# A fused attention and feed-forward trunk on eight cores: values taken in absorbed form from turned tokens

**Profile.** One profiled execution on the slowest core, in us unless ns is written; L12 is line 12 of the kernel. 1 busy time (PEld: TensorE's weight loads), 2 busy tenths in 40 slices (PEclk: granted clock), 3 DMA queues, 4 the chain that ended last, 5 costly groups with the idle time before them and its releaser, 6 DMA issues.

```text
span 1198.7 us, 16265 instructions; the slowest of 8 cores (1180.0 to 1198.7 us)
## 1 busy us (share of the span) xinstructions
PE 1065.1 (89%) x5608; PEld 745.5 (62%) x5608; DVE 699.0 (58%) x931; ACT 470.8 (39%) x626; POOL 51.8 (4%) x98
## 2 busy tenths in 40 slices
PE   3488879899999899999987888979999999999976
PEld 0166657678888799999984546645555555553312
DVE  2444446864665756575463335878988889880001
ACT  2322233323223222122313025758778787860000
POOL 3000001000000001010010000000000000000000
PEclk9588988898988888888987997889989999998998
DMA  9999858798587699998249416989999999999995
GB/s 270 337 283 316 293 208 265 275 303 297 189 284 281 236 324 305 283 330 285 84 118 319 163 71 224 337 300 323 323 330 333 326 331 332 335 329 335 335 327 215
DMA packets 85148, 334.26 MB, mean 279 GB/s; under 512 B 9415, under 2 KB 13335, under 8 KB 76617
## 3 DMA queue, kind: packets, MB, share of 16 engines
q1 hardware_dynamic: 66861, 242.90, 60.7%
q0 software_dynamic: 12688, 82.47, 20.7%
q10 hardware_dynamic: 5520, 7.87, 1.8%
HBM read 324.79 MB, written 8.41 MB: 278 GB/s over the span
## 4 chain that ended last, share of the span: by engine, by line
PE 68%; DVE 12%; DMA 7%; issue 5%; ACT 4%; SPq 3%; DVEq 0%; ACTq 0%; POOLq 0%
PE ps L944 19%; PE ps L741 14%; PE ps L705 8%; PE ps L610 5%; PE ps L991 4%; PE ps L706 4%; PE ps L716 4%; DVE ffn_work L1616 3%; PE ps L612 2%; ACT ffn_work L1007 2%; DVE weight_low L1579 2%; PE ps L566 2%; DMA normed<-in_xT 2%; DMA spare_ring<-in_stream 2%; SPq L464 1%
## 5 line engine op out<-in xcount | busy, mean ns | idle before, releaser
L1006 ACT ACTIVATE projection_high<-weight_ring 128x1024 fp32r<-128x1024 f32 x78 | 81.3, 1056 | 214.0 <-PE ps L741 98.5
L1351 DVE TENSOR_TENSOR projection_low<-weight_ring,projection_high 128x1024 fp32r<-128x1024 f32 x78 | 94.0, 1222 | 120.9 <-ACT projection_high L1006 120.7
L944 PE MATMUL ps<-weight_high,ffn_in_high 128*66 128x512 f32 x352 | 144.9, 412 | 18.4 <-DVE weight_low L1579 11.8
L741 PE MATMUL ps<-projection_high,normed_high 128*128 128x256 f32 x480 | 143.2, 298 | 3.9 <-DVE key_stage L1396 3.9
L944 PE MATMUL ps<-weight_low,ffn_in_high 128*66 128x512 f32 x352 | 143.4, 407 | 0.0
L944 PE MATMUL ps<-weight_high,ffn_in_low 128*66 128x512 f32 x352 | 143.3, 407 | 0.0
L741 PE MATMUL ps<-projection_low,normed_high 128*128 128x256 f32 x480 | 142.8, 297 | 0.0
L741 PE MATMUL ps<-projection_high,normed_low 128*128 128x256 f32 x480 | 142.7, 297 | 0.0
L1579 DVE TENSOR_TENSOR weight_low<-late_ring,weight_high 128x1024 fp32r<-128x1024 f32 x87 | 104.4, 1221 | 16.2 <-ACT weight_high L1006 15.4
L741 PEld LDWEIGHTS ps<-projection_high,normed_high 128*128 128x128 f32 x480 | 100.7, 210 | 6.3 <-issue 5.1
L741 PEld LDWEIGHTS ps<-projection_low,normed_high 128*128 128x128 f32 x480 | 100.7, 210 | 0.5
(11 more groups left out here) (289 smaller groups left out, 1908.7 us busy)
## 6 DMA issues: line engine op xcount, KB each, us to landing
weight_ring<-in_stream SPq DMA_DIRECT2D x173, 512.0 KB, 8.9
late_ring<-in_stream SPq DMA_DIRECT2D x123, 512.0 KB, 8.9
ada_ring<-in_ada_rest POOLq DMA_DIRECT2D x43, 1024.0 KB, 8.3
spare_ring<-in_stream SPq DMA_DIRECT2D x57, 512.0 KB, 9.2
ada_third<-in_ada_rest POOLq DMA_DIRECT2D x21, 1024.0 KB, 9.4
probs_ring<-in_stream SPq DMA_DIRECT2D x39, 512.0 KB, 9.3
hidden_ring<-in_stream SPq DMA_DIRECT2D x26, 512.0 KB, 9.9
head_ring<-in_stream SPq DMA_DIRECT2D x20, 512.0 KB, 12.0
```

The lines of the kernel that those rows point to most:

```text
L741: ins = mm(ps[:, b + i // 2, (i % 2) * VW:(i % 2 + 1) * VW], xt[:, k, c0:c0 + P], wt[:, kk, :], start=(k == 0 and n == 0 and i % 2 == 0), ...
L944: ins = mm(ps[0:EXT, u % 2, :], t[:, k, :], w[:, kk, :], start=(k == 0 and i == 0), stop=(k == KT - 1 and i == 2))
L1006: return nc.scalar.activation(to, frm, func, scale=scale, **more)
L1351: tt(p_lo[:, g % SPLIT_B, :], raw(g), p_hi[:, g % SPLIT_B, :].bitcast(F32), ALU.subtract).then_inc(pl_ok, 1)
```

**Old kernel.**

| what | before |
|---|---|
| time, median of 3 runs (lowest to highest) | 1179.27 us (1178.99 to 1188.21) |
| profiled execution, slowest core | 1198.7 us (cores: 1180.0 to 1198.7) |
| TensorE busy | 1065.1 us, 89% |
| VectorE busy | 699.0 us, 58% |
| ScalarE busy | 470.8 us, 39% |
| moved by DMA | 334.26 MB, mean 279 GB/s |

**Reference program.**

```python
hn = rmsnorm(tokens, g1) * (1 + scale1) + shift1     # 512 latent and 256 context tokens, 2048 wide
p  = hn @ w_in                                       # all queries, keys, values, gates
# latent attention, 6 heads; values are c_kv @ w_uv
# bidirectional mLSTM, 4 heads of 192: weights(q, k, decays) @ v_ml,  v_ml = hn @ w_in[:, v_ml]  (768 columns)
# neighbourhood attention, 4 heads of 128: softmax(q k + bias) @ v_na, v_na = hn @ w_in[:, v_na] (512 columns)
h = x + gate1 * (concat(mla, mlstm * sigmoid(o), na) @ w_out)
h = h + gate2 * conv_ffn(rmsnorm(h, g2) * (1 + scale2) + shift2)
out = rmsnorm(h, gf)
# shift1 ... gate2 = silu(c) @ ada_w + ada_b, ada_w is 2048 x 12288
```

**Patch.** The value slots are gone. The attention weights of a group of four heads, 264 columns (`GROUP`), are multiplied with the normed tokens first, and the result, 2048 features by 264, with the value weights: (weights x tokens) x value weights in place of weights x (tokens x value weights). For this the tokens are needed with tokens on partitions: `turn_tokens` multiplies both halves by a rounded identity, and ScalarE and VectorE copy the sums out. `mix_tokens` and `mix_values` then run through 16 feature tiles for the neighbourhood heads and 16 for the mLSTM, in plain float32, the second one step behind the first. The order of units becomes neighbourhood, mLSTM, latent; the mLSTM's and the latent heads' queries, scores and turns are placed between the 32 steps. The value weights, the same bytes as before, come as they are used by ScalarE's queue, and no values are stored and read back. Of the 64 pieces of `ada_w`, 40 are summed by the end of the projection stage and 24 during attention. The rows of `w_out` are put in the new order of heads.

```diff
 def projection_slots():
-    slots, own, wide = [], 0, 0
-    for kind, first, units, parts in (("shared", FIRST_T, SHARED, SH_Q), ("value", 0, N_VAL, VA_Q)):
-        for a in range(first, units):
-            for j in range(parts):
-                for _ in range(2 if wide < UQ else 1):
-                    if own < OWN_U * UQ:
-                        u, q = divmod(own, UQ)
-                        slots.append(("own", u, q, q == UQ - 1))
-                        own += 1
-                slots.append((kind, a, j, j == parts - 1))
-                wide += 1
+    slots, own = [], 0
+    for wide in range(WIDE_SLOTS):
+        if wide < WIDE_SLOTS - SH_Q:
+            for _ in range(3 - wide % 2):
+                u, q = divmod(own, UQ)
+                slots.append(("own", u, q, q == UQ - 1))
+                own += 1
+        a, j = divmod(wide, SH_Q)
+        slots.append(("shared", FIRST_T + a, j, j == SH_Q - 1))
+    assert own == OWN_U * UQ
     return slots
...
-FREE_STEPS = [n for n, (kind, a, j, last) in enumerate(PROJ) if (kind, a) != ("value", N_VAL - 1) and not (kind == "shared" and last and a >= S_MK)]
 ADA_FIRST = 4
-ADA_AT = [n for n, (kind, a, j, last) in enumerate(PROJ) if kind != "own" and (kind, a) != ("value", N_VAL - 1)
-          for _ in range(2 if n in FREE_STEPS else 1)][0:ADA2 - ADA_FIRST]
-assert ADA_FIRST + len(ADA_AT) == ADA2
+ADA_AT = [n for n, slot in enumerate(PROJ) if slot[0] == "shared" for _ in range(2)]
+ADA_MID = ADA_FIRST + len(ADA_AT)
...
-UNITS = [("ml", h) for h in range(ML_H)] + [("mla", h) for h in range(PACKS)] + [("na", h) for h in range(NA_H)]
+UNITS = [("na", h) for h in range(NA_H)] + [("ml", h) for h in range(ML_H)] + [("mla", h) for h in range(PACKS)]
+U_ML, U_MLA = NA_H, NA_H + ML_H
+GROUP = NA_H * EXT
+assert NA_H == ML_H
+NA_SLOTS = KT // KQ
+def values_used(c):
+    return KQ * (c + 1) if c < NA_SLOTS else KT + c - NA_SLOTS + 1
+def value_before(c):
+    if c < NA_SLOTS + 2:
+        return c - 2
+    return c - RING_V if c >= NA_SLOTS + RING_V else NA_SLOTS - 1
+ML_SCORES, SUMS_TURN, SUMS_PICK = (1, 8, 10, 12), 4, 6
+ML_TURNS = (9, 11, 13, 15)
+Q_AT, NA_OUT_AT, QA_AT, KVT_AT, PACK_AT, Z_AT, HEADS_AT = KT, KT + 1, KT + 2, KT + 3, KT + 5, KT + 11, KT + 13
...
+            for n in range(LATE):
+                if n == 0:
+                    sp.wait_ge(qa_done, 1)
+                elif LATE_H <= n < LATE_H + LATE_A or n >= LATE_H + LATE_A + LATE_L + 1:
+                    s = n - LATE_H - (0 if n < LATE_H + LATE_A else LATE_L + 1)
+                    last_k = min(KT, -(-(s + 1) * SLOT // COLS))
+                    sp.wait_ge(tok_done, KT + last_k)
+                elif n == LATE_H + LATE_A:
+                    sp.wait_ge(ada_ok, ADA2)
+                elif n == LATE_H + LATE_A + 1:
+                    sp.wait_ge(s_done, U)
+                    sp.wait_ge(kvt_done, 3)
+                sp.dma_start(slot(T_OUT + n), A["stream"][T_OUT + n]).then_inc(loaded(T_OUT + n)[0], 16)
...
-                    w = [t.rearrange("p (k c) -> p k c", c=VW) for t in w]
-                    for kk in range(VA_K):
-                        k = VA_K * j + kk
-                        for i in range(KEYT):
-                            c0 = i * P if i < LATT else C_CTX + (i - LATT) * P
-                            for n, (xt, wt) in enumerate(parts((x_hi, x_lo), w)):
-                                ins = mm(ps[:, b + i // 2, (i % 2) * VW:(i % 2 + 1) * VW], xt[:, k, c0:c0 + P], wt[:, kk, :],
-                                         start=(k == 0 and n == 0 and i % 2 == 0), stop=(k == KT - 1 and n == 2),
-                                         skip_group_check=True)
...
+            def turn_tokens(k):
...
+                for i in range(KEYT):
+                    c0 = i * P if i < LATT else C_CTX + (i - LATT) * P
+                    to = ps[:, b + i // 4, i % 4 * P:(i % 4 + 1) * P]
+                    mm(to, x_hi[:, k, c0:c0 + P], ident_r[:, :], start=True, stop=False)
+                    ins = mm(to, x_lo[:, k, c0:c0 + P], ident_r[:, :], start=False, stop=True)
+                ins.then_inc(xt_done, 1)
...
+            def mix_tokens(n):
+                g, k = divmod(n, KT)
+                if n == 0:
+                    pe.wait_ge(t_ok, NA_H)
+                    pe.wait_ge(xt_act, KT // 2)
+                    pe.wait_ge(xt_dve, KT // 2)
+                if n == KT:
+                    pe.wait_ge(t_ok, U_MLA)
+                if n >= 2:
+                    pe.wait_ge(tok_ok, n - 1)
+                for i in range(KEYT):
+                    ins = mm(ps[:, 4 + n % 2, 0:GROUP], hn[:, k, i * P:(i + 1) * P], heads_turned[g][:, i, :], start=(i == 0), stop=(i == KEYT - 1))
+                ins.then_inc(tok_done, 1)
+            def mix_values(n):
+                g, k = divmod(n, KT)
+                c = k // KQ if g == 0 else NA_SLOTS + k
+                pe.wait_ge(*values_loaded(c))
+                values = value_place(c)
+                pe.wait_ge(tok_ok, n + 1)
+                if n == KT:
+                    pe.wait_ge(o_rows, 1)
+                for h in range(NA_H):
+                    tokens = z[:, n % 2, h * EXT:(h + 1) * EXT]
+                    if g == 0:
+                        at_h = slice(k % KQ * WIN + h * NA_D, k % KQ * WIN + (h + 1) * NA_D)
+                        ins = mm(ps[0:EXT, 6, h * NA_D:(h + 1) * NA_D], tokens, values[:, at_h], start=(k == 0 and h == 0),
+                                 stop=(k == KT - 1), skip_group_check=True)
                     else:
+                        at_h = slice(h % 2 * ML_D, (h % 2 + 1) * ML_D)
+                        ins = mm(ps[0:EXT, 6 + h // 2, at_h], tokens, values[:, h * ML_D:(h + 1) * ML_D],
+                                 start=(k == 0 and h % 2 == 0), stop=(k == KT - 1), skip_group_check=True)
+                ins.then_inc(v_used, 1)
...
+            for k in range(6):
+                turn_tokens(k)
             scores(0)
+            turn_tokens(6)
             scores(1)
-            latent_queries()
-            pe.wait_ge(qa_ok, 2)
-            keys_by_token(0, 6)
-            keys_by_token(1, 7)
-            pe.wait_ge(kvt_ok, 1)
-            keys_by_token(2, 6)
-            for u in range(ML_H):
-                turn(u)
-                scores(u + 2)
-                mixed(u)
-            for u in range(ML_H, ML_H + PACKS):
-                turn(u)
-                scores(u + 2)
-            mix_latents()
-            for u in range(ML_H + PACKS, U):
-                turn(u)
-                if u + 2 < U:
-                    scores(u + 2)
-                if u == ML_H + PACKS:
+            turn_tokens(7)
+            turn_tokens(8)
+            turn(0)
+            turn_tokens(9)
+            turn_tokens(10)
+            turn(1)
+            scores(2)
+            turn_tokens(11)
+            scores(3)
+            turn_tokens(12)
+            turn_tokens(13)
+            turn(2)
+            turn_tokens(14)
+            turn_tokens(15)
+            turn(3)
+            for n in range(2 * KT):
+                mix_tokens(n)
+                if n >= 1:
+                    mix_values(n - 1)
+                if n in ML_SCORES:
+                    scores(U_ML + ML_SCORES.index(n))
+                if n == SUMS_TURN:
+                    turn_sums()
+                if n == SUMS_PICK:
+                    pe.wait_ge(sums_ok, 2)
+                    for r in range(LATT):
+                        ins = mm(ps[0:EXT, 2, 0:SCANS], own_keys[:, r, :], by_key[:, r, :], start=(r == 0), stop=(r == LATT - 1))
+                    ins.then_inc(within_done, 1)
+                if n in ML_TURNS:
+                    turn(U_ML + ML_TURNS.index(n))
+                if n == Q_AT:
+                    queries()
+                    swap_key_pairs()
+                if n == NA_OUT_AT:
+                    turn_heads(0)
+                if n == QA_AT:
+                    latent_queries()
+                if n == KVT_AT:
+                    pe.wait_ge(q_rot, 1)
+                    pe.wait_ge(o_act, 1)
+                    keys_by_token(0, 2)
+                    keys_by_token(1, 3)
+                if n == KVT_AT + 1:
+                    pe.wait_ge(kvt_ok, 1)
+                    keys_by_token(2, 2)
+                if PACK_AT <= n < PACK_AT + PACKS:
+                    scores(U_MLA + n - PACK_AT)
+                if PACK_AT < n <= PACK_AT + PACKS:
+                    turn(U_MLA + n - PACK_AT - 1)
+                if n == Z_AT:
+                    mix_latents()
+                if n == HEADS_AT:
                     mla_heads()
-                mixed(u)
+            mix_values(2 * KT - 1)
...
+            def load_values(c):
+                if c == 0:
+                    act.wait_ge(xt_done, KT)
+                elif c == NA_SLOTS + 2:
+                    act.wait_ge(s_done, U_MLA)
+                elif c >= 2:
+                    act.wait_ge(v_used, values_used(value_before(c)))
```

(155 more changed lines are left out.)

689 lines of the change are left out of this document (292 added, 397 removed).

**Forecast.** TensorE was taken to bound the projection stage and DMA the part from w_out on. Work of -189, -20 and +158, filled idle time of -25 and waits of +25 gave about -51 us: 1129 us, range 1095 to 1160.

**Outcome.** New time over old: 1.033, so slower.

| | before | after |
|---|---|---|
| time, median of 4 runs | 1181.42 us | 1221.8 us |
| ratio, 95% interval | | 1.033 [1.026, 1.04] |
| profiled execution, slowest core | 1198.7 us | 1217.3 us |
| cores | 1180.0 to 1198.7 us | 1203.8 to 1217.3 us |
| moved by DMA | 334.26 MB | 326.31 MB |

What follows compares the result with a forecast made beforehand.

Steps and rivals of the forecast that it cites:

- the forecast of 51 us less: Whole kernel: -189 - 20 + 158 - 25 + 25 = about -51 us, so 1129 us.
- TensorE's work falls by 51 us: Before w_out: products of 189.4 and 20 us removed, 158 us added, so TensorE has 51 us less.
- DMA waits of some 15 us: Projection stage: about 72 MB in roughly 225 us asks 320 GB/s, above 299 before, making some 15 us of waits.
- Mixing steps fill the 25 us that TensorE is idle in the old attention stage: Attention, 625.3 to 737.6 us before: independent mixing steps can fill some 25 us of TensorE's idle time.
- VectorE's scans cost 10: VectorE's scans now stand between the copies and the decay weights, adding 10 us.
- The part from w_out on is left alone: From w_out on, some 460 us, DMA at 320 GB/s sets the pace; the change leaves this part alone.
- The strongest way to the other side: VectorE's single order of work holds TensorE's dependent steps; 65 us more waits give 1193 us; slower by over 1%: 0.04.

**Why the prediction was wrong.**

The changed kernel takes 1221.8 us, 3.3% more than the 1181.4 us before; 1129 us had been forecast. The main cause is the order of VectorE's work in the projection stage. Behind each finished tile of mLSTM keys it does the tile's taps (its convolution) and two 1 MB pieces of ada_w (2.3 us each) before it makes the low half of the next weight slot, the part of the weights that their rounded high half leaves out, for which TensorE waits before that slot. After the change three own slots of some 1.5 us follow a key tile, two of them ready, to bridge that; before, it was one, then a shared or value slot of 8 to 11 us, and the tile's last slot carried one piece. With the two pieces put ahead of the taps, and all work kept, the kernel took 1190.4 us: this edit alone wins back 31 of the 40 us lost. On core 0 TensorE's idle time in the projection stage fell from 60.2 to 31.6 us by it, and the stretch behind, in which tokens are turned, from 66.1 to 56.4 us. The order itself is old, but before the change only 4.0 to 10.1 us of waits per core ended with a low half, so there it cost little. That the shorter cover of matrix work uncovered it is read from the slot lists and the traces; no run changed the slots alone.

Point by point, with the stages of core 0 of both profiles (spans 1182.1 and 1217.3 us). Against the forecast of 51 us less, 9 us of work were not saved, the projection stage waited 33 us more than counted, attention 31 us more, and the head and the last stages took 12 us more; the other 5 us lie between the spans and the measured times:

- *TensorE's work falls by 51 us: nearly, it fell by 42.* TensorE's busy time fell by 186.2 us in the projection stage and rose by 144.3 in attention, a net 41.9 us. The new groups, turned tokens, mix_tokens and mix_values, were forecast at 30, 88 and 40 us and were busy for 34.8, 96.6 and 43.2. Rates taken per column from other float32 products of the same kernel carried to within 10%.
- *"DMA waits of some 15 us" in the projection stage: wrong, in size and in kind.* This step failed first. Idle time there rose by 48.5 us (11.7 to 60.2), and the reason given, that 320 GB/s would be asked for, did not apply: the stage moved 235 GB/s, at a DMA share of 0.68. 57 us of the idle time ended with VectorE's low half. The average hid it, as VectorE was busy for only 165 of the stage's 293 us; what mattered was what stands in front of the one operation that TensorE waits for. With the 36 sums cut to 64 of 2048 columns, every byte still loaded, the kernel took 1183.8 us, no more than 7 us below the one with the sums merely moved. With five places for the stream in place of three it took 1208.1 us: ScalarE's 73 us of waiting for slots vanished, and TensorE's idle time fell only from 60 to 47 us. So the short ring is a second cause, worth 14 us by itself and less beside the moved pieces.
- The Trainium skill, in "TensorE: Matmul & The Clock Gate", section "Architectural detail: the array is 16× 32×32, not 1× 128×128", calls ScalarE's and VectorE's queues strict FIFO. The trace agrees: the low half that started at 398.73 us, whose high half was there by 392.6, stood behind the taps and 4.5 us of sums that nothing at hand needed.
- *Mixing steps fill the 25 us that TensorE is idle in the old attention stage, VectorE's scans cost 10: wrong.* That stage was idle for 22.1 us in the trace that the forecast read and 20.3 on core 0, and instead of some 10 the new one is idle for 36.4. 22.7 of these lie in the stretch in which tokens are turned, ahead of all mixing: 12.3 us until the first copies of turned tokens, since both copying engines still had the last key tile, the query taps and two pieces before them, then waits for the softmax. The mixing steps themselves did close up, 188.8 us busy of 202.6, with 13 us on value slots not yet landed. The prediction let steps fill gaps that come before the steps can start.
- *The part from w_out on is left alone: nearly.* Out and up took 2.2 us more, down 4.2, and the head before the projection stage 6.0; no run isolated why.
- *The strongest way to the other side* was VectorE's one order of work holding TensorE back in attention, with 65 us of waits. The engine was the right one, the stage mostly not: attention's idle time rose by 16.1 us.

Whether the form itself pays is shown narrowly, and on one chip: with the pieces moved and five places together the ratio to the kernel before was 0.990 [0.986, 0.994] on a chip where the kernel before took 1193.2 us; on the chip where that took 1182.3 this kernel was not run. 27.0 us of idle time in the projection stage remained even then. 24.0 of them ended with a low half, in the longest wait behind ScalarE's work on the finished key tile and VectorE's taps; no run moved these. The division of the turning stretch (66 us) between its products and the chain of copies and softmax is open too. With TensorE kept busy through its 12.3 us wait, the stretch's granted clock rose from 0.63 to 0.77 but the kernel took 1229.1 us, no gain; with the pieces moved and half of the turning products left out the stretch fell from 56.4 to 45.3 us.

**What to carry to other kernels.**

Long matrix work that is taken away can also have been the cover for the short engines' dependent steps: before counting the saving, read for each remaining step what its feeding engine does between two of its operations, and how long TensorE's work in hand lasts meanwhile. A helper engine that is 56% busy can still set the pace when unhurried work stands ahead of urgent work in its queue; first move the unhurried work into the time in which that engine waits anyway, and only then pay for deeper rings. Waits attributed to DMA may be in part echoes of a late consumer: here 73 us of them vanished and the kernel gained 14.

**What the hardware showed that was not expected.**

Kernel after, core 0, where the granted clock of the 20 us before is 1.00: the last key products, 512 and 256 columns wide in turn, and the first turning products of 128 columns, all of the rounded type.

```profile
479.62 0.40 PE L712 MATMUL ps<-normed_low,projection_high 128*128 128x512 f32 x1
479.85 0.28 PE L713 MATMUL ps<-normed_low,projection_high 128*128 128x256 f32 x1
479.97 0.39 PE L712 MATMUL ps<-normed_high,projection_low 128*128 128x512 f32 x1
...
481.41 0.27 PE L747 MATMUL ps<-ident_r,normed_low 128*128 128x128 f32 x1
481.52 0.27 PE L746 MATMUL ps<-ident_r,normed_high 128*128 128x128 f32 x1
481.63 0.28 PE L747 MATMUL ps<-ident_r,normed_low 128*128 128x128 f32 x1
```

The products of 128 columns start 0.11 us apart. One of 256 columns takes 0.12 us until the next starts, one of 512 takes 0.23. So at the same clock going from 512 to 256 columns halved the time, and going from 256 to 128 saved almost nothing. (The value products, 256 columns wide, took 0.133 us each, 9.60 us for 72, in the dense stage before, where the granted clock from 520 to 524 us on core 0 was 0.81.) Behind the 12.3 us wait the turning products ran at 0.21 us each; the granted clock from 497 to 505 us is 0.50, the level of 1.2 GHz, and before the wait, at 2.4 GHz, TensorE had been fully busy. The Trainium skill, in "TensorE: Matmul & The Clock Gate", section "What's actually happening", calls the throttled state the default, from which activity releases the clock. The trace agrees: 1.00 before the wait, 0.50 behind it.

The time from issue to landing of a 512 KB slot did not follow the number of places for it. Its median, by core, was 7.8 to 8.7 us with three places, 7.4 to 10.5 with five, 7.0 to 8.3 with three and the pieces moved, and 6.3 to 7.5 with five and the pieces moved.
